# The transposed input in memory by token tile: stores in rows of 8 KB, loads in pieces of 512 bytes

## The chip, the cores and the metric

The kernel runs on one core of one Trainium2 chip. The metric is the device time of one execution in microseconds, as the median of several runs. The engines are TensorE (PE, with its weight loads PEld), VectorE (DVE), ScalarE (ACT), GpSimd (POOL) and SyncE (SP, which here only issues transfers).

## What is computed

One inference step of a decoder with two layers, over 1024 new prompt tokens and 8 sample tokens, all 2048 wide and in float32. The first layer is recurrent: normalise x, multiply by `w_in` into u and a gate, a convolution over four tokens, two block-diagonal gates, a scan over time, and a projection. Around it stands a residual with a norm of its own, and this sum is where the transposed input is needed a second time:

```
out = y @ w_out
x1  = x + rmsnorm(out, g_post)
```

The second layer is attention over a window of 128 tokens with 8 key heads, gated and projected in the same way, and again `x1 + rmsnorm(out, g_post)`. Besides the two outputs, the convolution rows, the hidden state and the new keys and values are returned.

## The kernel before

All products are taken with the width on the partitions and the tokens on the free axis: 16 tiles of 128 x 1032 (1024 prompt tokens and 8 samples). Each float32 operand is split into a high and a low part, and three products stand for one. x arrives with the tokens on the partitions, so PE turns it first.

**The opening** (PE `turn_x` L502; ACT L876 to L890; VectorE L1287 to L1297) goes over nine token tiles, eight of 128 tokens and one of 8. For each tile PE makes 16 transposes, ACT copies them out of PSUM into one of two buffers `st` (L883), and VectorE multiplies them by the norm's weight and splits them (one L1291, sixteen L1295). ACT also stores the tile from `st` to `x_t` in memory (L889). It may fill a buffer again when VectorE has finished the tile before last but one (semaphore `x_lo`, L879) and the store from this buffer has landed (`xt_out`, L880).

`x_t` is laid out `(16, 128, 1032)`: width tile, partition, token. A token tile of 128 tokens is therefore stored as 16 pieces of 512 bytes per partition. It is read twice, for the sum x1.

**The first output projection** (out = y @ w_out) has two passes over the 16 chunks of 128 output columns. The first pass takes the tokens 0 to 639, the second 640 to 1031. Every chunk needs four quarters of weights, 256 KB each. SP loads a quarter into `raw` when POOL has finished the quarter that lay there (L298). In the second pass ACT makes the high part (`split_hi`, L974), POOL the low part (L468), and PE multiplies (L645). ACT runs through one fixed order: for chunk m it splits the four quarters of chunk m + 1, then reads chunk m out of PSUM and stores it to `o_t` (`out_read`, L976 to L993), and after the chunks -1, 1, 3 and 5 it issues loads for four width tiles of `o_t` and of x, tokens 0 to 639 (`head_loads`, L1010; the numbers in `LOAD_AT`). From chunk 3 on the tiles of x1 are formed: VectorE (L1495, L1496, L1508), ACT (`x1_tile`, L1024), and a store of the finished tile to `x1_t` (L1038).

**The tail of x1**: while the last chunk is multiplied, SP issues the same loads for the tokens 640 to 1031, one quarter of the width after the other (L350 to L357). VectorE then forms the 16 tiles (L1499, L1500, L1508), ACT stores them to `x1_t`, and a slot is used again after four tiles, when its store has landed (L1491). PE begins the second layer with the tokens 0 to 639 meanwhile (`opening`, L680).

SP issues into one queue (q1 in the profile), ACT into another (q10), and both feed the same 16 DMA engines. The profile leaves out numbers in names, so that `x_t` there is both x_t and x1_t: L889, the first four loads of L1015 and the loads of L356 are x_t; L1038, L405 and the last four of L1015 are x1_t, which the second projection uses in the same way.

Of the kernel before, what the change touches and what calls it, by code (L numbers as in the profile page):

```python
# [21 lines left out]
P = 128  # L22
D = 2048
SEQ = 1024
NB = 8
NT = SEQ + NB
GROUPS = 3
TG = NT // GROUPS
KT = D // P
QK = 4  # L30
# [47 lines left out]
def program(nc, t, ctx):  # L78
# [3 lines left out]
    def dram(name, shape):  # L82
        return nc.dram_tensor(name, shape, F32, kind="Internal").ap()
# [2 lines left out]
        return ctx.enter_context(nc.semaphore(name))  # L86


    x_t = dram("x_t", (KT, P, NT))
    y_t = dram("y_t", (KT, P, NT))  # L90
    o_t = dram("o_t", (KT, P, NT))
    x1_t = dram("x1_t", (KT, P, NT))
# [4 lines left out]
    land = xsp[:, :, :, :].bitcast(F32)  # L97
# [22 lines left out]
    st = sb("st", [P, 2, KT, P], where=z)  # L120
# [142 lines left out]
    def _(sp):  # L263
# [86 lines left out]
        for kq in range(NQ):  # L350

            sp.wait_ge(S["w_used"], Q_B - NQ + kq + 1 + CREDIT)
            for m in range(2):
                sp.wait_ge(S[f"o_out{m}"], 16 + 16 * (O_ITERS + kq * 2 + 2))
            for half, src in ((1, x_t), (0, o_t)):
                sp.dma_start(land[:, kq * QK:kq * QK + QK, half, RA:NT], src[kq * QK:kq * QK + QK, :, RA:NT].rearrange("k p n -> p k n"))\  # L356
                    .then_inc(LAND[kq], 16)  # L357

        def group(i, first):
            b = i * 40 + W_B  # L360
# [496 lines left out]
    def _(act):  # L857
# [18 lines left out]
        for n in range(9):  # L876
            w = P if n < 8 else NB
            if n >= 2:
                act.wait_ge(S["x_lo"], n - 1)  # L879
                act.wait_ge(S[f"xt_out{n % 2}"], 16 * (n // 2))  # L880
            for j in range(NQ):
                act.wait_ge(S["x_turned"], n * NQ + j + 2)
                act.activation(st[:, n % 2, j * QK:(j + 1) * QK, 0:w],  # L883
                               ps[:, 4 + j, 0:QK * P].rearrange("p (k c) -> p k c", k=QK)[:, :, 0:w], ACT.Copy)\
                    .then_inc(S["x_staged"], 1)
            xt = xr[0:w, n % 3, :]
            act.activation(xt, xt, ACT.Square, accum_out=sxs[0:w, 0, n:n + 1]).then_inc(S["x_squared"], 1)
            act.wait_ge(S["x_staged"], (n + 1) * NQ)
            act.dma_start(x_t[:, :, n * P:n * P + w].rearrange("k p c -> p k c"), st[:, n % 2, :, 0:w])\  # L889
                .then_inc(S[f"xt_out{n % 2}"], 16)  # L890

        act.wait_ge(S["bias_sb"], 1)
# [20 lines left out]
        def restage(loaded, cols, quarters, tiles=QK):  # L913

            for kq in quarters:
                act.wait_ge(LAND[kq], loaded)
                for k in range(kq * QK, kq * QK + tiles):
                    act.activation(xsp[:, k, 0, 0:cols], land[:, k, 1, 0:cols], ACT.Copy).then_inc(S["stage_hi"], 1)
# [91 lines left out]
        def head_loads(kq, done, x):  # L1010

            for m in range(2):
                act.wait_ge(S[f"o_out{m}"], 16 + 16 * (done // 2 + kq * 2 + 2))
            for half, src in ((0, o_t), (1, x)):
                act.dma_start(land[:, kq * QK:kq * QK + QK, half, 0:RA], src[kq * QK:kq * QK + QK, :, 0:RA].rearrange("k p n -> p k n"))\  # L1015
                    .then_inc(LAND[kq], 16)

        def roots(done, places):

# [37 lines left out]
        for j in range(NQ):  # L1057
            split_hi(RAW_O1B, Q_O1B, 0, j)
        out_read(C_O1, 0, KT - 1, HEAD)
        head_loads(0, 0, x_t)  # L1060
        for m in range(KT):
            for j in range(NQ):
                if m < KT - 1:
                    split_hi(RAW_O1B, Q_O1B, m + 1, j)
                if j == 1:
                    for k in range(KT):
                        if X1_AT[k] == m:
                            x1_tile(k, k)
            out_read(C_O1, 0, m + KT, TAIL)
            if m == 0:  # L1070
                roots(2, [ps[:, X0 + g, 0:HALF] for g in range(2)])
            if m == KT - 2:
                roots(4, [rstd[:, at:at + w] for at, w in HEAD])
            if m in LOAD_AT:
                head_loads(LOAD_AT[m], 0, x_t)
        roots(6, [ps[:, 3, 0:RB]])
        for k in range(KT):
            x1_tile(k, k + KT)
# [92 lines left out]
        def attention(i, last):  # L1171
            todo = [(16, 0, lambda: keys_values(i))]
            todo += [(72, 0, lambda: sample_keys(i)), (73, 1, lambda: sample_new_key(i)), (75, 1, lambda: sample_turned(i)),
                     (77, 0.5, lambda: sample_new_value(i)), (77, 1, lambda: sample_exp(i)), (79, 1, lambda: sample_probs(i))]
            for j in range(4):
                at = ATT_AT[j] * 8
                for b in range(NBLK):
                    todo.append((at + b + 3, 0.5, lambda j=j, b=b: output_low(i, j, b)))
                    todo.append((at + b + 2, 1, lambda j=j, b=b: turned(i, j, b)))
                    todo.append((at + b, 2, lambda j=j, b=b: exps(i, j, b)))  # L1180
                g = G_CHUNK[j]
                todo.append((g * 8 + (9.7 if g in ATT_AT else 8), 3, lambda j=j, g=g: gate_tanh(gb, i * 4 + j + 2 * A_ITERS, g % 2, B_COLS)))
                if not last or j < 2:
                    todo.append((g * 8 + 12, 0, lambda j=j: store_y(i, j)))
            if last:
                for kq, at in enumerate((79.5, 81, 83)):
                    todo.append((at, 4, lambda kq=kq: restage(96, SEQ, (kq,))))
                todo.append((85, 4, lambda: restage(96, SEQ, (3,), 2)))
                todo.append((85, 5, lambda: last_tiles(i)))
            for _, _, f in sorted(todo, key=lambda x: x[:2]):  # L1190
                f()
# [61 lines left out]
    def _(dve):  # L1253
# [100 lines left out]
        def restage(before, cols, quarters, tiles=QK):  # L1354

            for n, kq in enumerate(quarters):
                for k in range(kq * QK, kq * QK + tiles):
                    dve.wait_ge(S["stage_hi"], before + n * QK + k % QK + 1)
                    dve.tensor_tensor(xsp[:, k, 1, 0:cols], land[:, k, 1, 0:cols], xsp[:, k, 0, 0:cols].bitcast(F32), ALU.subtract)\  # L1359
                        .then_inc(S["stage_used"], 1)  # L1360
# [124 lines left out]
        def x1_tile(k, n):  # L1485

            at, w = (0, RA) if n < KT else (RA, RB)
            x1 = fin[:, (k % 4) * RA:(k % 4) * RA + w]
            o, x = land[:, k, 0, at:at + w], land[:, k, 1, at:at + w]
            dve.wait_ge(LAND[k // QK], 48 if n < KT else 80)  # L1490
            dve.wait_ge(S[f"x1_out{k % 4}"], n // 4 * 16 + 16)  # L1491
            if n:
                dve.wait_ge(S["x1_ready"], n)
            if n < KT:
                own.link(dve.tensor_tensor(ps[:, 1:3, 0:HALF], halves(o), ps[:, X0:X0 + 2, 0:HALF], ALU.mult))  # L1495
                dve.scalar_tensor_tensor(out=halves(x1), in0=ps[:, 1:3, 0:HALF], scalar=prm[:, k, R_GPOST:R_GPOST + 1], in1=halves(x),  # L1496
                                         op0=ALU.mult, op1=ALU.add).then_inc(S["x1_ready"], 1)
            else:
                own.link(dve.tensor_tensor(ps[:, 4, 0:w], o, ps[:, 3, 0:w], ALU.mult))  # L1499
                dve.scalar_tensor_tensor(out=x1, in0=ps[:, 4, 0:w], scalar=prm[:, k, R_GPOST:R_GPOST + 1], in1=x,  # L1500
                                         op0=ALU.mult, op1=ALU.add).then_inc(S["x1_ready"], 1)
# [216 lines left out]
        def final(k, n, at, w, landed):  # L1718

            slot = fin[:, (k % 6) * RA:(k % 6) * RA + w]  # L1720
            dve.wait_ge(LAND[k // QK], landed)
            if n >= 6:
                dve.wait_ge(S["fin_turned"], n - 5)
            own.link(dve.tensor_tensor(slot, land[:, k, 0, 0:w], rstd[:, at:at + w], ALU.mult))
            dve.scalar_tensor_tensor(out=slot, in0=slot, scalar=prm[:, k, R_BPOST:R_BPOST + 1], in1=land[:, k, 1, 0:w],
                                     op0=ALU.mult, op1=ALU.add).then_inc(S["fin_ready"], 1)

        first_pass(C_O2, 2 * KT)
        for m in range(KT):
            add_squares(C_O2, 2 * KT, m + KT, m % 2, TAIL)  # L1730
            if m == 0:
                inverse_root((S["norm_mm"], 4), 8, [(rstd[:, at:at + w], ps[:, X0 + g, 0:w]) for g, (at, w) in enumerate(HEAD)])\
                    .then_inc(S["rstd_ready"], 1)
                dve.wait_ge(S["rstd_ready"], 4)
            for k in range(KT):
                if FIN_AT[k] == m + 1:
                    final(k, k, 0, RA, 128)
        dve.wait_ge(S["o_sq"], 4 * KT + 2)
        dve.sem_inc(S["acc_ready"], 1)
        inverse_root((S["norm_mm"], 5), 10, [(rstd[:, RA:NT], ps[:, X0, 0:RB])]).then_inc(S["rstd_ready"], 1)  # L1740
        dve.wait_ge(S["rstd_ready"], 5)
        for k in range(KT):
            final(k, k + KT, RA, RB, 160)


# [21 lines left out]
```

## Time and profile before

| | |
|---|---|
| median of 3 runs | 2889.92 us (2883.73 to 2893.32) |
| the profiled execution | 2882.63 us, span 2880.6 us |
| PE busy | 2782.2 us, 97% of the span |
| VectorE, ACT, POOL busy | 1251.2, 797.2, 1416.5 us |
| granted PE clock, mean | 0.986 of full speed |
| transfers | 277.35 MB, 386508 packets, 96 GB/s over the span |
| stores of x_t | 8 of 1024 KB and one of 64 KB, 9.0 us to landing (median of the 8) |
| loads of x_t and x1_t by ACT | 8 of 1280 KB, 10.8 us to landing |
| loads of x_t and x1_t by SP | 8 of 784 KB, 6.8 us to landing |

PE is the engine that is busy nearly all the time. What happens beside it matters only where PE waits, so stretches in which PE is idle are read in order of time: which engine or transfer it was that came last there. The idle time of an engine that PE does not wait for costs nothing.

### The profile page before, as it was taken

How to read it: one execution, taken by the hardware profiler on the slowest of the kernel's cores; microseconds unless marked ns; L12 is line 12 of the kernel's file. 1: busy time of each engine (PE TensorE's matmuls, PEld its weight loads, DVE VectorE, ACT ScalarE, POOL GpSimd, SP SyncE). 2: the span in 40 equal slices, each digit the busy share in tenths (PEclk: the TensorE clock that was granted, in tenths of full speed). 3: DMA queues.
4: the chain of work that ended last, by engine and by line, in shares of the span. 5: the costliest groups of instructions: out<-in, count | busy, mean ns of one | idle time of the engine just before them, and what ended most of it. 6: DMA issues, size and time to landing. Idle time of an engine off the chain costs nothing.

```text
span 2880.6 us, 51251 instructions
## 1 busy us (share of the span) xinstructions
PE 2782.2 (97%) x17620; PEld 2683.8 (93%) x17620; DVE 1251.2 (43%) x2900; ACT 797.2 (28%) x1856; POOL 1416.5 (49%) x2117
## 2 busy tenths in 40 slices
PE   5999999999999999899999999999999999999997
PEld 4999999999998999898899989998999899899996
DVE  8444354354347101563755165506541655400234
ACT  4123123213314102542422042204320332300343
POOL 1344354354446554566455645554555444455552
PEclk8999999999999999999999999999999999999998
DMA  8321121112124335872111211211121112433676
GB/s 272 101 64 45 60 62 62 40 62 69 40 66 159 106 96 166 262 245 82 39 50 58 62 41 49 60 58 38 48 65 58 38 48 96 135 96 99 199 243 211
DMA packets 386508, 277.35 MB, mean 96 GB/s; under 512 B 16248, under 2 KB 363705, under 8 KB 385209
## 3 DMA queue, kind: packets, MB, share of 16 engines
q1 hardware_dynamic: 310602, 187.84, 21.7%
q10 hardware_dynamic: 75720, 87.18, 9.0%
q8 instruction: 98, 1.61, 0.2%
q14 instruction: 88, 0.72, 0.1%
HBM read 217.19 MB, written 62.10 MB: 97 GB/s over the span
## 4 chain that ended last, share of the span: by engine, by line
PE 87%; DVE 7%; DMA 3%; issue 2%; ACT 1%; POOL 1%; SPq 0%; ACTq 0%; DVEq 0%; POOLq 0%
PE ps L548 54%; PE ps L645 20%; PE ps L587 3%; PE ps L715 2%; PE ps L741 2%; PE ps L728 2%; PE ps L631 2%; DVE xsp L1295 1%; DMA raw<-in_a_w_out 1%; DVE xsp L1359 1%; DVE xsp L1291 1%; ACT pt L1123 1%; DMA out_y_prompt<-stg 1%; DVE q L1590 0%; POOL wsp L468 0%
## 5 line engine op out<-in xcount | busy, mean ns | idle before, releaser
L548 PE MATMUL ps<-xsp,wsp 128*128 128x344 f32 (+2 forms) x10080 | 1642.3, 321 | 4.0 <-POOL wsp L442 2.2
L548 PEld LDWEIGHTS ps<-xsp,wsp 128*128 128x128 f32 x10080 | 1585.9, 188 | 44.1 <-issue 39.8
L645 PE MATMUL ps<-xsp,wsp 128*128 128x320 f32 (+1 forms) x4032 | 649.7, 323 | 9.9 <-POOL wsp L468 9.9
L645 PEld LDWEIGHTS ps<-xsp,wsp 128*128 128x128 f32 x4032 | 642.3, 189 | 12.4 <-POOL wsp L468 11.9
L430 POOL CAST wsp<-raw 128x512 fp32r<-128x512 f32 x272 | 223.4, 821 | 682.4 <-PE ps L548 361.6
L435 POOL TENSOR_SCALAR raw<-raw,prm 128x128 f32<-128x128 f32 x640 | 234.0, 383 | 486.4 <-PE ps L548 471.7
L432 POOL TENSOR_TENSOR wsp<-raw,wsp 128x512 fp32r<-128x512 f32 x272 | 408.0, 1500 | 50.5 <-POOL wsp L430 50.5
L1455 DVE TENSOR_TENSOR acc<-acc,stg 128x640 f32<-128x640 f32 (+1 forms) x64 | 73.7, 1151 | 527.7 <-ACT stg L989 265.8
L468 POOL TENSOR_TENSOR wsp<-raw,wsp 128x512 fp32r<-128x512 f32 x128 | 171.7, 1354 | 142.7 <-ACT wsp L974 142.5
L442 POOL TENSOR_TENSOR wsp<-raw,wsp 128x512 fp32r<-128x512 f32 x160 | 207.3, 1296 | 29.3 <-POOL wsp L439 29.3
L439 POOL TENSOR_SCALAR wsp<-raw 128x128 fp32r<-128x128 f32 x640 | 174.6, 299 | 31.2 <-POOL raw L435 31.2
L1110 ACT ACTIVATE mx<-mx 128x2 f32<-128x2 f32 x128 | 26.1, 204 | 450.6 <-DVE mx L1569 450.6
L1113 ACT ACTIVATE pp<-pp,mx 128x256 f32<-128x256 f32 (+1 forms) x256 | 122.9, 481 | 0.0
L974 ACT ACTIVATE wsp<-raw 128x512 fp32r<-128x512 f32 x128 | 79.2, 630 | 148.1 <-PE ps L645 87.3
L1597 DVE TENSOR_TENSOR ptl<-ps,pt 128x512 fp32r<-128x512 f32 (+1 forms) x128 | 84.0, 656 | 61.0 <-ACT pt L1123 60.7
L631 PE MATMUL ps<-xsp,wsp 128*128 128x320 f32 x576 | 93.5, 325 | 12.7 <-DVE xsp L1708 6.1
L631 PEld LDWEIGHTS ps<-xsp,wsp 128*128 128x128 f32 x576 | 90.3, 200 | 15.5 <-issue 8.6
L1563 DVE CUSTOM_DVE_ANT_0 pp<-ps,bb 128x256 f32<-128x256 f32 (+1 forms) x256 | 93.1, 401 | 26.3 <-PE ps L715 26.3
L904 ACT ACTIVATE csp<-cv 128x688 fp32r<-128x688 f32 x24 | 17.7, 769 | 300.2 <-DVE cv L1381 300.2
L587 PE MATMUL ps<-csp,wsp 128*128 128x344 f32 x576 | 98.5, 320 | 0.0
L1333 DVE TENSOR_TENSOR u<-ps,rstd 128x344 f32<-128x344 f32 x72 | 32.7, 509 | 145.9 <-PE ps L548 145.5
L587 PEld LDWEIGHTS ps<-csp,wsp 128*128 128x128 f32 x576 | 92.1, 188 | 0.0
(203 smaller groups left out, 2418.0 us busy)
## 6 DMA issues: line engine op xcount, KB each, us to landing
raw<-in_a_w_in SPq DMA_DIRECT2D x128, 256.0 KB, 2.8
raw<-in_a_w_out SPq DMA_DIRECT2D x128, 256.0 KB, 2.8
raw<-in_b_w_qg SPq DMA_DIRECT2D x128, 256.0 KB, 2.8
raw<-in_b_w_out SPq DMA_DIRECT2D x128, 256.0 KB, 2.8
o_t<-stg ACTq DMA_DIRECT2D x32, 320.0 KB, 2.2
xsp<-o_t ACTq DMA_DIRECT2D x8, 1280.0 KB, 6.7
xsp<-x_t ACTq DMA_DIRECT2D x8, 1280.0 KB, 10.8
xr<-in_x_prompt SPq DMA_DIRECT2D x8, 1024.0 KB, 8.0
```

The costliest lines, as they stand in the source:

```text
L430: pool.tensor_copy(hi, w).then_inc(S["w_hi"], 1)
L432: pool.tensor_tensor(lo, w, hi.bitcast(F32), ALU.subtract).then_inc(S["w_split"], 1)
L435: op = pool.tensor_scalar(w[:, k], w[:, k], prm[:, k0 + k, gain:gain + 1], 1.0, ALU.mult, ALU.mult)
L439: op = pool.tensor_scalar(hi[:, k], w[:, k], 1.0, 1.0, ALU.mult, ALU.mult)
L442: pool.tensor_tensor(lo, w, hi.bitcast(F32), ALU.subtract).then_inc(S["w_split"], 1)
L468: pool.tensor_tensor(wsp[:, j, 1], raw[:, j], wsp[:, j, 0].bitcast(F32), ALU.subtract).then_inc(S["w_split"], 1)
L548: return pe.matmul(ps[:, b0 + g, 0:w], wsp[:, slots[j], wh, k, :], xsp[:, kk, xh, at:at + w], start=(j == 0 and k == 0 and n == 0), stop=( ...
L587: op = pe.matmul(ps[:, X0 + gate, 0:TG], w, csp[:, g % 2, xh, k, :], start=(k == 0 and n == 0), stop=(k == 1 and n == 2))
L631: op = pe.matmul(ps[:, FIRST_BANK[c] + g, 0:w], wsp[:, n % NQ, wh, k, :], xsp[:, kq * QK + k, xh, at:at + w], start=(kq == 0 and k == 0 an ...
L645: op = pe.matmul(ps[:, b0 + g, 0:w], wsp[:, j, wh, k, :], xsp[:, j * QK + k, xh, at:at + w], start=(j == 0 and k == 0 and n == 0), stop=(j ...
L1113: op = act.activation(s, s, ACT.Exp, bias=mx[:, 1, hf:hf + 1], accum_out=mx[:, 4, hf:hf + 1])
L1563: op = dve.tensor_tensor_reduce(pp[:, b % 2, hf, lo:2 * BLK], ps[:, bank + hf, lo:2 * BLK], bb[:, j % 2, hf, lo:2 * BLK], 1.0, NEG, ALU.ad ...
```

## The change

`x_t` is laid out `(9, 128, 16, 128)`: token tile, partition, width tile, token in the tile. The store of a token tile of 128 tokens writes 8 KB per partition in one piece. A load of four width tiles then takes one issue per token tile: five for the tokens 0 to 639, in which a partition receives four pieces of 512 bytes each, and four for the tokens 640 to 1031 (three of that kind, and one with pieces of 32 bytes for the 8 samples). The loads of `o_t` and of `x1_t` stay as they are. Since each load counts 16 on the semaphores `land_in`, the values that are waited for behind them grow.

```diff
-    x_t = dram("x_t", (KT, P, NT))
+    x_t = dram("x_t", (9, P, KT, P))
...
-            for half, src in ((1, x_t), (0, o_t)):
-                sp.dma_start(land[:, kq * QK:kq * QK + QK, half, RA:NT], src[kq * QK:kq * QK + QK, :, RA:NT].rearrange("k p n -> p k n"))\
-                    .then_inc(LAND[kq], 16)
+            k4 = slice(kq * QK, kq * QK + QK)
+            for n in range(RA // P, 9):
+                w = P if n < 8 else NB
+                sp.dma_start(land[:, k4, 1, n * P:n * P + w], x_t[n, :, k4, 0:w]).then_inc(LAND[kq], 16)
+            sp.dma_start(land[:, k4, 0, RA:NT], o_t[k4, :, RA:NT].rearrange("k p n -> p k n")).then_inc(LAND[kq], 16)
...
-            act.dma_start(x_t[:, :, n * P:n * P + w].rearrange("k p c -> p k c"), st[:, n % 2, :, 0:w])\
+            act.dma_start(x_t[n, :, :, 0:w], st[:, n % 2, :, 0:w])\
                 .then_inc(S[f"xt_out{n % 2}"], 16)
...
-            for half, src in ((0, o_t), (1, x)):
-                act.dma_start(land[:, kq * QK:kq * QK + QK, half, 0:RA], src[kq * QK:kq * QK + QK, :, 0:RA].rearrange("k p n -> p k n"))\
-                    .then_inc(LAND[kq], 16)
+            k4 = slice(kq * QK, kq * QK + QK)
+            act.dma_start(land[:, k4, 0, 0:RA], o_t[k4, :, 0:RA].rearrange("k p n -> p k n")).then_inc(LAND[kq], 16)
+            if x is None:
+                for n in range(RA // P):
+                    act.dma_start(land[:, k4, 1, n * P:(n + 1) * P], x_t[n, :, k4, :]).then_inc(LAND[kq], 16)
+            else:
+                act.dma_start(land[:, k4, 1, 0:RA], x[k4, :, 0:RA].rearrange("k p n -> p k n")).then_inc(LAND[kq], 16)
...
-            dve.wait_ge(LAND[k // QK], 48 if n < KT else 80)
+            dve.wait_ge(LAND[k // QK], 112 if n < KT else 192)
```

On ACT, in the second pass of the first output projection, this is the stretch from the splits for chunk 2 to those for chunk 3, with the load after chunk 1 between them. Before (`wsp` is the split weight, `stg` the chunk read out, `xsp` the place that the loads fill):

```order
L974 ACTIVATE wsp<-raw 128x512 x4
L988 ACTIVATE stg<-ps 128x392
L989 ACTIVATE stg<-ps 128x392
L993 DMA o_t<-stg 128x392
L1015 DMA xsp<-o_t 128x4x640
L1015 DMA xsp<-x_t 128x4x640
L974 ACTIVATE wsp<-raw 128x512 x4
```

The same stretch of ACT after the change, where the lines stand two further down:

```order
L976 ACTIVATE wsp<-raw 128x512 x4
L990 ACTIVATE stg<-ps 128x392
L991 ACTIVATE stg<-ps 128x392
L995 DMA o_t<-stg 128x392
L1017 DMA xsp<-o_t 128x4x640
L1020 DMA xsp<-x_t 128x4x128 x5
L976 ACTIVATE wsp<-raw 128x512 x4
```

One issue for x has become five, all of them ahead of the next splits. On SP, the loads for the tail of x1 are, before, these pairs, of which there are four:

```order
L356 DMA xsp<-x_t 128x4x392
L356 DMA xsp<-o_t 128x4x392
L356 DMA xsp<-x_t 128x4x392
L356 DMA xsp<-o_t 128x4x392
L356 DMA xsp<-x_t 128x4x392
```

and after the change:

```order
L358 DMA xsp<-x_t 128x4x128 x3
L358 DMA xsp<-x_t 128x4x8
L359 DMA xsp<-o_t 128x4x392
L358 DMA xsp<-x_t 128x4x128 x3
L358 DMA xsp<-x_t 128x4x8
L359 DMA xsp<-o_t 128x4x392
```

Here the load of `o_t` has moved behind four issues where it stood behind one.

## Rows read from the trace of the kernel before

**Rows 1.** Page, chain that ended last: share of the span by engine.
```profile
PE 87%; DVE 7%; DMA 3%; issue 2%; ACT 1%; POOL 1%; SPq 0%; ACTq 0%; DVEq 0%; POOLq 0%
```

**Rows 2.** Order of time, opening: start us, us, engine, line, [idle before <- what ended it].
```profile
27.87 9.61 DVE L1295 SCALAR_TENSOR_TENSOR xsp<-st,prm,xsp 128x128 fp32r<-128x128 f32 x16
...
39.23 2.06 ACT L883 ACTIVATE st<-ps 128x512 f32<-128x512 f32 x4 [9.62 <-DMA x_t<-st]
39.72 4.29 DVE L1295 SCALAR_TENSOR_TENSOR xsp<-st,prm,xsp 128x128 fp32r<-128x128 f32 x16
```

**Rows 3.** Stretch 26 to 76: us, busy PE, PEld, DVE, ACT, POOL, clock, DMA share, GB/s.
```profile
26.00:76.00 50.00, 31.89 (x192) 30.22 (x192) 49.75 (x117) 24.89 (x41) 8.57 (x8) 0.79 0.97 290
```

**Rows 4.** DMA queues, 1147 to 1153 us: packets, MB, share of 16 engines.
```profile
q10 hardware_dynamic: 766, 1.92, 82.8%
q1 hardware_dynamic: 744, 0.37, 21.0%
```

**Rows 5.** DMA queues, 1125 to 1200 us, and loads issued: count, KB, us to landing.
```profile
q10 hardware_dynamic: 6096, 13.99, 51.7%
q1 hardware_dynamic: 14104, 7.01, 32.7%
...
xsp<-o_t ACTq DMA_DIRECT2D x4, 1280.0 KB, 7.3
```

**Rows 6.** Order of time, second pass of the first output projection.
```profile
1127.90 1.15 ACT L974 ACTIVATE wsp<-raw 128x512 fp32r<-128x512 f32 x2 [2.61 <-DMA o_t<-stg]
...
1132.54 12.79 PE L645 MATMUL ps<-xsp,wsp 128*128 128x392 f32 x69
...
1143.99 0.70 ACTq L1015 DMA_DIRECT2D xsp<-x_t  x1
1144.80 0.63 ACT L974 ACTIVATE wsp<-raw 128x512 fp32r<-128x512 f32 x1 [1.74 <-issue]
1145.60 2.54 POOL L468 TENSOR_TENSOR wsp<-raw,wsp 128x512 fp32r<-128x512 f32 x2 [1.04 <-ACT wsp L974]
...
1158.00 6.73 PE L645 MATMUL ps<-xsp,wsp 128*128 128x392 f32 x36 [1.37 <-POOL wsp L468]
...
1165.34 11.01 PE L645 MATMUL ps<-xsp,wsp 128*128 128x392 f32 x60 [0.61 <-POOL wsp L468]
...
1166.71 1.16 ACT L974 ACTIVATE wsp<-raw 128x512 fp32r<-128x512 f32 x2 [1.60 <-issue]
...
1178.16 8.27 PE L645 MATMUL ps<-xsp,wsp 128*128 128x392 f32 x36 [1.81 <-POOL wsp L468]
...
1187.71 11.01 PE L645 MATMUL ps<-xsp,wsp 128*128 128x392 f32 x60 [1.29 <-POOL wsp L468]
...
1189.09 1.16 ACT L974 ACTIVATE wsp<-raw 128x512 fp32r<-128x512 f32 x2 [1.59 <-issue]
...
1200.55 1.69 PE L645 MATMUL ps<-xsp,wsp 128*128 128x392 f32 x8 [1.83 <-POOL wsp L468]
```

**Rows 7.** Waits, 1130 to 1270 us: us in total, times, longest us.
```profile
PE ps L645 <- POOL wsp L468: 9.9, 6, 3.0
```

**Rows 8.** Order of time, SP's last six loads (first, fifth and sixth).
```profile
2831.34 0.37 SPq L405 DMA_DIRECT2D xsp<-x_t  x1
...
2834.62 1.86 SPq L405 DMA_DIRECT2D xsp<-x_t  x1
2836.54 1.90 SPq L405 DMA_DIRECT2D xsp<-o_t  x1
```

**Rows 9.** DMA queue of SP, 2831 to 2838.44 us.
```profile
q1 hardware_dynamic: 1700, 2.05, 77.0%
```

**Rows 10.** DMA issues, whole span: count, KB, us to landing.
```profile
ident<-in_ident SPq DMA_DIRECT2D x1, 64.0 KB, 1.9
```

**Rows 11.** Stretch 1270 to 1294 us, columns as in rows 3.
```profile
1270.00:1294.00 24.00, 23.90 (x143) 22.16 (x142) 17.24 (x20) 6.47 (x15) 15.43 (x36) 1.00 1.03 351
```

**Rows 12.** Order of time, tail of x1, fifth tile.
```profile
1291.87 0.57 DVE L1499 TENSOR_TENSOR ps<-xsp,ps 128x392 f32<-128x392 f32 x1 [1.25 <-DMA x_t<-stg]
```

More of the change, by code:

```diff
@@ L1059, in _ @@
         out_read(C_O1, 0, KT - 1, HEAD)
-        head_loads(0, 0, x_t)
+        head_loads(0, 0, None)
         for m in range(KT):
@@ L1074, in _ @@
             if m in LOAD_AT:
-                head_loads(LOAD_AT[m], 0, x_t)
+                head_loads(LOAD_AT[m], 0, None)
         roots(6, [ps[:, 3, 0:RB]])
@@ L1186, in attention @@
                 for kq, at in enumerate((79.5, 81, 83)):
-                    todo.append((at, 4, lambda kq=kq: restage(96, SEQ, (kq,))))
-                todo.append((85, 4, lambda: restage(96, SEQ, (3,), 2)))
+                    todo.append((at, 4, lambda kq=kq: restage(208, SEQ, (kq,))))
+                todo.append((85, 4, lambda: restage(208, SEQ, (3,), 2)))
                 todo.append((85, 5, lambda: last_tiles(i)))
@@ L1736, in _ @@
                 if FIN_AT[k] == m + 1:
-                    final(k, k, 0, RA, 128)
+                    final(k, k, 0, RA, 240)
         dve.wait_ge(S["o_sq"], 4 * KT + 2)
@@ L1742, in _ @@
         for k in range(KT):
-            final(k, k + KT, RA, RB, 160)
+            final(k, k + KT, RA, RB, 272)
 _OUTS = [("y_prompt", (1, SEQ, D)), ("y_sample", (NB, 1, D)), ("prompt_conv", (1, 1, 3, D)), ("prompt_h", (1, 1, D)),
```

## Prediction

> **What bounds the kernel now.** I read the chain that ended last first, because it says which engine a microsecond has to be taken from: matmuls on PE hold 87% of it, VectorE 7%, transfers 3% [rows 1]. The change touches transfers only, so it can cost or save time at three places: the opening, where x is turned and stored; the second pass of the first output projection, where ACT loads the pieces for the sum x1 = x + norm(o); and the last columns of x1, loaded by SP. For each of them I read the order of time, then the transfers of that stretch.
>
> In the opening ACT waits 9.62 us for the store of tile 1, which looks like the price of 512-byte rows. But the pieces of VectorE follow one another without a gap: its sixteen L1295 of tile 1 run from 27.87 to 37.48, those of tile 2 from 39.72, and only tile 2's L1291 lies between [rows 2]. From 26 to 76 us it is busy 49.75 of 50.00 us, while PE works 31.89 [rows 3]. The reader is to see that the opening is as long as VectorE's list, not as long as the stores.
>
> In the second pass every chunk (48 matmuls) takes four weight quarters of 256 KB through SP's queue (q1), and four times ACT's queue (q10) brings 2 x 1280 KB beside them. Where both queues have work, they move the same number of packets, not of bytes: 766 against 744 [rows 4]. A packet of q10 took 101.8 ns (51.7% of 16 engines over 75 us, 6096 packets of 2295 B), one of q1 27.8 ns (14104 of 497 B) [rows 5]. So weights ordered just after a large load come late, ACT waits for them before it splits them, and PE then stands idle for 9.9 us in 6 places [rows 7].
>
> **The change part by part.** The sum is made against the profiled execution, 2882.63 us, of which the span is 2880.6. That is 7.3 us under the median of the runs, 2889.92; I add the result to the median.
>
> Stores of x (ACT, nine, in the opening): the rows of 512 B become rows of 8 KB. ACT's wait for them may fall from 9.62 us to nothing, but VectorE is what the next tile waits for: it ends tile 1 at 37.48, and ACT starts tile 3 at 39.23, so 1.75 us is all that ACT could move up, and VectorE has tile 2 to do in that time [rows 2]. Gain 0; a loss is excluded because fewer packets share the engines with the x loads, which come well ahead of VectorE anyway. If VectorE were not the cover, the 9.62 us would be the prize (a rival below).
>
> Loads of x for the first 640 columns (ACT, four times): one issue becomes five, each with 128 x 4 pieces of 512 B. In transfer time 512 packets of 2560 B (2560/2295 x 101.8 = 113.5 ns, over 16 engines 3.6 us) become 2560 packets of 512 B (28.6 ns, 4.6 us): 1.0 us more per load, and the data are first used three chunks or more later, so this is hidden. The Trainium skill, "DMA: Bandwidth & Descriptors", section Specifications, puts the line rate at 512 B and above. By it the 1.0 us would be nothing; the rows say 22.5 GB/s per engine for q10's packets and 17.9 for 512 B. With the rule the sum below would be 0.7 us lower.
>
> What I do not take as hidden is ACT itself. An issue costs it up to 0.70 us today (L1015 in [rows 6]). At the end of the kernel SP issues six loads of 32 descriptors per engine one behind the other; the first takes 0.37 us, the fifth and sixth hold it for 1.86 and 1.90 us [rows 8]. By the end of the sixth 1700 packets of 512 and 1568 B with 2.05 MB had moved [rows 9]; that makes some 1117 of the larger, 70 per engine, so 192 - 70 = 122 were outstanding. I read this as a queue that takes about 125 descriptors per engine and holds the issuer above that. A changed load is 32 for o_t plus 5 x 32 for x, with 8 of the store just before it: 200. The last piece is accepted when some 72 have gone, which is the store, o_t and the first piece of x. o_t lands 7.3 us after its issue [rows 5], its last packet leaves between 5.4 and 7.3 us (1.9 us is what the 64 KB of ident took to land on an idle machine, nearly all of it fixed [rows 10]), and the first piece needs 32 x 28.6 to 57 ns, 0.9 to 1.8 us. ACT is free 6.3 to 9.1 us after the first issue instead of 1.1: 5.2 to 8.0 later. From below the bound is 1.5 us, four further issues of 0.37 that nothing holds [rows 8]. I take 6, since the weights that were ordered earlier run out while ACT is held, and o_t then goes faster.
>
> Behind ACT's issues stands L974, the high part of the next weight quarter, behind it POOL's low part (it starts 0.8 us after L974 and takes 1.27), behind that PE. The slack of that quarter today, with 2.2 us of PE per quarter (11.01 us for 60 matmuls is 0.18 each, 12 to a quarter) [rows 6]:
> - load 0: L974 at 1127.90, ready 1130.0, PE comes to it at 1132.54: slack 2.5.
> - load 1: L974 at 1144.80, POOL from 1145.60, ready 1146.9; PE comes two chunks or 17.6 us after 1132.54, at 1150.1: slack 3.2.
> - load 2: L974 at 1166.71, ready 1168.8; PE is two quarters into its stretch from 1165.34, at 1169.7: slack 0.9.
> - load 3: L974 at 1189.09, ready 1191.2; PE at 1187.71 + 4.4: slack 0.9.
>
> New stalls of PE: 3.5 + 2.8 + 5.1 + 5.1 = 16.5 us. What goes in return: while ACT is held, the weights that are late today arrive, and small x packets give q1 more turns. The waits behind late quarters (1.37 at 1158.00, 1.81 at 1178.16, 1.83 at 1200.55) fall away: 5.0 [rows 6]. Of the other 4.9 of the 9.9 us, which lie behind the x1 tiles on ACT, I let half go: 2.4. Net +9.1 us. Bounds: with 1.5 us of holding, 1.2 of new stalls against at most 9.9 of old ones, -8.7; with 8.0 and nothing given back, 5.5 + 4.8 + 7.1 + 7.1 = +24.5.
>
> Loads for the last 392 columns (SP, four times): one issue for x becomes four. x goes from 32 packets of 1568 B per engine (70 ns in proportion, 2.2 us) to 96 of 512 B (2.7 us) and 32 of 32 B, so the queue is busy 0.5 to 1 us longer per load. The engines are already full from 1270 to 1294 us (share 1.03) [rows 11]. VectorE comes to its fifth tile, the first that needs the second load, only at 1291.87, 22 us after the stretch began [rows 12]; there is room. What has none is the store of each x1 tile, whose slot the fourth tile after it waits for: VectorE stood 1.25 us before that fifth tile for it. I take +1; bounds -1.25 (small packets let the stores through) and +4 (four rounds of slots, 1 us each). SP itself is held longer, and behind it stand the next four weight quarters, which PE wants only when the tiles are done.
>
> The larger wait counts, the renamed reads and the later loads of x1_t (still two issues) cost nothing. Sum: 9.1 + 1 = +10.1 us: 2893 for the profiled execution, 2900 on the median.
>
> **The rivals.**
> - ACT is not held. For it: with 72 descriptors in its queue today the second issue takes only 0.70 us, and the limit is read from SP alone. The Trainium skill, the same page, section "Issuing engines are not separate DMA queues", says that the time an issuer needs is usually small beside the transfer; by that rule this case is the right one. Against it: the 1.90 us. It decides if the five pieces together hold ACT under 2.5 us. Then 1.2 of new stalls stand against the 5.0 of late quarters: -4, 2886, no slower than before.
> - ACT is held at the upper end and nothing is given back, because each x1 tile on ACT is now late too: +25, 2915. For it: slack is only 0.9 us at loads 2 and 3. Against it: late weights are waited for anyway.
> - The opening follows the stores after all, for which the 9.62 us speak and VectorE's 49.75 of 50 us speaks against. That takes 9.6 off: about 2890 with ACT held, 2876 without.
>
> **How the numbers follow.** Forecast 0.58, ACT not held 0.25, upper end 0.12, opening 0.05. A measurement of this kernel tells 0.3% (8.7 us) from no change, so slower begins at 2898.6. The forecast, with its own range of 2890 to 2909, lies mostly above: 0.34 slower, 0.24 same. Not held: 0.22 same, 0.03 faster. Upper end: 0.12 slower. Opening: 0.03 same, 0.02 faster. Together slower 0.46, same 0.49, faster 0.05. The range of 2884 to 2914 leaves out the lower part of the unheld case and the upper half of the 25 us.
>
> **What would show it.** Right: in the second pass the fourth and fifth x issues on ACT take over 1.5 us, the next L974 comes 5 us or more after the first, and PE waits for POOL near all four loads, some 19 us in all (16.5 and the 2.5 that stay) in place of 9.9; VectorE's list in the opening is as long as before. Wrong: every issue stays under 0.7 us; or late weights remain beside held issues; or VectorE gets gaps in the opening, or a shorter list.

## The result and the profile after

| | before | after |
|---|---|---|
| median of 20 runs each, same chip | 2887.81 us | 2896.31 us |
| ratio | 1 | 1.0024 [1.0017, 1.0031] |
| profiled execution / its span | 2882.63 / 2880.6 us | 2899.20 / 2897.4 us |
| granted PE clock, mean | 0.986 | 0.982 |
| the second pass, from PE's sum ahead of it to PE's sum at its end (L654, after L656) | 1131.70 to 1266.34: 134.6 us | 1134.70 to 1274.93: 140.2 us |

The change costs 0.24%, which is 6.9 us of 2887.8 (4.9 to 9.0); the two medians lie 8.5 us apart. One of the 20 runs after took 3079.92 us at a granted clock of 0.841, and the ratio leaves it out as a slow run. The forecast was +10.1, just above the interval. The two profiles lie 16.6 us apart, which is more than the medians, because the profiled execution of before is 5.2 us under its median and that of after 2.9 over. Of the 16.8 us between their spans, 3.0 lie ahead of the second pass and 7.6 behind the tail of x1, in stretches that the change doesn't touch. Such stretches differ between the kernels below too: in one that keeps the old layout and the old loads (ACT delayed 2.9 us) the pass begins 3.1 us later than before. So one profile each settles no single microsecond, and only the stretches that the change touches are compared below.

The chain that ended last has lost its transfers and gained issues on ACT, against 3% DMA and 0% ACTq in [rows 1]:

```profile
PE 87%; DVE 7%; issue 1%; ACT 1%; DMA 1%; ACTq 1%; POOL 0%; SPq 0%; DVEq 0%; POOLq 0%
```

**The opening.** VectorE's and ACT's rows in order of time (start us, us, engine, line, [idle before <- what ended it]); L1301, L1297 and L885 answer to L1295, L1291 and L883 of [rows 2]:

```profile
28.40 9.61 DVE L1301 SCALAR_TENSOR_TENSOR xsp<-st,prm,xsp 128x128 fp32r<-128x128 f32 x16
37.93 2.28 DVE L1297 TENSOR_TENSOR xsp<-st,prm 128x2048 fp32r<-128x2048 f32 x1
40.25 4.29 DVE L1301 SCALAR_TENSOR_TENSOR xsp<-st,prm,xsp 128x128 fp32r<-128x128 f32 x16
```

```profile
38.04 2.06 ACT L885 ACTIVATE st<-ps 128x512 f32<-128x512 f32 x4 [7.90 <-DVE xsp L1301]
```

ACT no longer waits for a store; it waits 7.90 us for VectorE. VectorE's list is as long as before: from its first L1297 at 19.54 to the end of its last L1301 at 79.70 it is 60.2 us, before from 19.01 to 79.21 also 60.2. The same stretch as [rows 3]:

```profile
26.00:76.00 50.00, 31.04 (x192) 29.37 (x192) 49.75 (x116) 25.57 (x41) 10.01 (x8) 0.83 0.75 280
```

VectorE is busy 49.75 of 50 us again, while the share of time in which the DMA engines are busy fell from 0.97 to 0.75. Nothing waited for what was saved there.

**The second pass.** ACT in order of time; L1017 is the o_t load, L1020 the five x pieces, L976 the high part of the next weight quarter:

```profile
1128.76 1.28 ACTq L1017 DMA_DIRECT2D xsp<-o_t  x1
1130.08 6.34 ACTq L1020 DMA_DIRECT2D xsp<-x_t  x5
1136.51 2.19 ACT L976 ACTIVATE wsp<-raw 128x512 fp32r<-128x512 f32 x4 [8.22 <-issue]
...
1149.56 0.40 ACTq L1017 DMA_DIRECT2D xsp<-o_t  x1
1149.99 5.95 ACTq L1020 DMA_DIRECT2D xsp<-x_t  x5
1156.04 2.23 ACT L976 ACTIVATE wsp<-raw 128x512 fp32r<-128x512 f32 x4 [6.96 <-issue]
...
1170.06 0.40 ACTq L1017 DMA_DIRECT2D xsp<-o_t  x1
1170.49 7.38 ACTq L1020 DMA_DIRECT2D xsp<-x_t  x5
1177.97 0.63 ACT L976 ACTIVATE wsp<-raw 128x512 fp32r<-128x512 f32 x1 [8.38 <-issue]
...
1193.07 0.39 ACTq L1017 DMA_DIRECT2D xsp<-o_t  x1
1193.49 7.95 ACTq L1020 DMA_DIRECT2D xsp<-x_t  x5
1201.54 0.63 ACT L976 ACTIVATE wsp<-raw 128x512 fp32r<-128x512 f32 x1 [8.94 <-issue]
```

Each time ACT is held for 6 to 8 us by its own five issues, and the split behind them starts only then. PE over the whole pass:

```profile
1138.73 17.46 PE L647 MATMUL ps<-xsp,wsp 128*128 128x392 f32 x96 [2.80 <-POOL wsp L470]
1158.26 17.47 PE L647 MATMUL ps<-xsp,wsp 128*128 128x392 f32 x96 [2.06 <-POOL wsp L470]
1180.19 19.52 PE L647 MATMUL ps<-xsp,wsp 128*128 128x392 f32 x96 [4.46 <-POOL wsp L470]
1203.76 71.32 PE L647 MATMUL ps<-xsp,wsp 128*128 128x392 f32 x384 [4.05 <-POOL wsp L470]
```

Where [rows 6] has waits of 0.6 to 3 us spread over the pass, there are now exactly four, one behind each load, 13.4 us in all against 9.9 in 6 places [rows 7]. And two of the four stretches are slow as matmuls: 312 undisturbed ones take 56.22 us (in four of the kernels below), which is 17.30 for 96 and 69.19 for 384; here 19.52 and 71.32 stand, 2.2 and 2.1 us more. The rows of short stretches behind the fourth wait say why (columns as in [rows 3], the last but two is the granted clock):

```profile
1202.00:1204.00 2.00, 0.24 (x1) 0.27 (x2) 0.00 (x0) 2.00 (x5) 1.65 (x2) 0.50 1.15 290
1204.00:1206.00 2.00, 2.00 (x7) 2.00 (x8) 0.23 (x1) 1.74 (x4) 2.00 (x2) 0.50 1.06 341
1206.00:1208.00 2.00, 2.00 (x8) 2.00 (x7) 1.97 (x3) 0.00 (x0) 1.65 (x2) 0.50 0.96 294
1208.00:1210.00 2.00, 2.00 (x12) 2.00 (x11) 2.00 (x4) 0.63 (x1) 1.07 (x1) 0.84 0.76 228
1210.00:1212.00 2.00, 2.00 (x13) 2.00 (x12) 1.36 (x3) 1.41 (x3) 0.81 (x2) 1.00 0.24 60
```

After PE stood still for 4.05 us, the granted clock is 0.50, the level of 1.2 GHz, and it is back at 2.4 GHz only between 1208 and 1210. In 2 us at 0.50 seven or eight matmuls pass, at 1.00 thirteen. Behind the third wait (4.46 us) it is 0.50 too, from 1180 to 1184; behind the first two it is 1.00.

So of the 5.6 us that the pass is longer in these two profiles, 3.5 are waits (13.4 - 9.9). The other 2.1 are the matmuls themselves: the two slow stretches take 4.3 us more than undisturbed, before there is one, the 8.27 us for 36 matmuls in [rows 6] that take 6.49 undisturbed, 1.8 more; and the many short waits of before each cost some 0.2 us more behind them (6.73 for 36).

**The transfers** from 1125 to 1200 us, as in [rows 5]:

```profile
q10 hardware_dynamic: 11828, 12.30, 53.0%
q1 hardware_dynamic: 13584, 6.75, 31.7%
...
xsp<-o_t ACTq DMA_DIRECT2D x4, 1280.0 KB, 7.2
xsp<-x_t ACTq DMA_DIRECT2D x20, 256.0 KB, 7.9
```

The packets of ACT's queue nearly doubled at about the same share, and VectorE waits for none of the loads. The data of the load are not late; the engine that ordered them is. ACT's waits for weight quarters, which were 28.6 us in 12 places between 1100 and 1300 us, are 6.2 us in 4.

**The tail.** VectorE's fifth tile of the last columns, which answers to [rows 12]:

```profile
1300.63 0.57 DVE L1505 TENSOR_TENSOR ps<-xsp,ps 128x392 f32<-128x392 f32 x1 [1.43 <-DMA x_t<-stg]
```

It starts 25.7 us after the second pass ended, before 25.5. From the pass's end to the first matmul of the next layer it is 49.3 us (1274.93 to 1324.20), before 48.6 (1266.34 to 1314.99). The kernels below bear this difference out: the six that read the tail from the old layout take 48.4 to 48.7 us, the two that read it from the new one 49.2 and 49.8.

### The profile page after: what moved, and what is told of

It reads as the page before. It is cut to its first block, busy times and chain, and to the rows that moved or that the text cites. A ratio compares the mean times of both kernels' runs of the same rounds, so it can differ in the third digit from the quotient of the medians.

```text
span 2897.4 us, 51279 instructions
## 1 busy us (share of the span) xinstructions
PE 2791.5 (96%) x17620; PEld 2692.9 (93%) x17620; DVE 1255.3 (43%) x2900; ACT 796.1 (27%) x1856; POOL 1417.8 (49%) x2117
## 4 chain that ended last, share of the span: by engine, by line
PE 87%; DVE 7%; issue 1%; ACT 1%; DMA 1%; ACTq 1%; POOL 0%; SPq 0%; DVEq 0%; POOLq 0%
PE ps L550 53%; PE ps L647 21%; PE ps L589 3%; PE ps L717 2%; PE ps L743 2%; PE ps L730 2%; PE ps L633 2%; DVE xsp L1301 1%; DVE xsp L1365 1%; ACTq L1020 1%; DVE xsp L1297 1%; ACT pt L1129 1%; DVE q L1596 1%; DMA out_y_prompt<-stg 1%; DMA x_t<-stg 0%
## 5 line engine op out<-in xcount | busy, mean ns | idle before, releaser
L444 POOL TENSOR_TENSOR wsp<-raw,wsp 128x512 fp32r<-128x512 f32 x160 | 207.1, 1294 | 29.3 <-POOL wsp L441 29.3
L976 ACT ACTIVATE wsp<-raw 128x512 fp32r<-128x512 f32 x128 | 78.8, 629 | 166.5 <-PE ps L647 105.1
```

Of the source, the lines that this page charges most:

```text
L444: pool.tensor_tensor(lo, w, hi.bitcast(F32), ALU.subtract).then_inc(S["w_split"], 1)
```

## The experiments

All of them but the second, which is about the tail, change only how ACT issues the loads in the second pass, or what it does behind them. The first four ran beside runs of the kernel before of 2886.26 us median, the other four beside 2887.68. "Held" is the time that the x issues of one load took ACT, least and most of the four loads. "PE waits" is TensorE behind GpSimd's half of the split between 1100 and 1300 us. The pass is measured as in the table above. The last three columns are from one profile each, and the second experiment shows how far they vary by themselves.

| kernel | ratio | held, us | PE waits, us | pass, us |
|---|---|---|---|---|
| before | 1 | 0.6 to 0.7 | 9.9 in 6 | 134.6 |
| after | 1.0024 [1.0017, 1.0031] | 6.0 to 8.0 | 13.4 in 4 | 140.2 |
| five pieces, old layout | 1.0024 [1.0014, 1.0034] | 6.1 to 8.7 | 13.3 in 4 | 141.2 |
| new layout for tail only | 1.0009 [0.9999, 1.0018] | as before | 6.6 in 4 | 131.5 |
| three of the pieces later | 0.9987 [0.9979, 0.9996] | 1.2 (two), 5.3 to 6.3 (all five) | 5.2 in 5 | 129.4 |
| ACT delayed 2.9 us | 0.9991 [0.9982, 1.0000] | as before | 6.0 in 6 | 130.9 |
| ACT delayed 7.5 us | 1.0046 [1.0029, 1.0063] | as before | 17.2 in 4 | 148.0 |
| x load one chunk later | 0.9968 [0.9957, 0.9978] | 0.4 to 1.2 (one) | 2.5 in 2 | 125.4 |
| all five pieces later | 0.9972 [0.9962, 0.9982] | 0.4 to 1.1 (each), 2.1 to 3.0 (all five) | 5.1 in 4 | 127.8 |
| five issues, large rows | 0.9994 [0.9983, 1.0004] | 2.4 to 3.2 | 9.2 in 8 | 134.6 |

**Five pieces with the old layout.** Stores and tail as before; only ACT's x load is cut.

```diff
+                for n in range(RA // P):
+                    act.dma_start(land[:, k4, 1, n * P:(n + 1) * P], x_t[k4, :, n * P:(n + 1) * P].rearrange("k p n -> p k n")).then_inc(LAND[kq], 16)
```

> Old layout of x_t, old stores, old loads for the tail; only ACT's load of x for the tokens 0 to 639 goes out as five issues with pieces of 512 bytes, as in the changed kernel. If the loss comes from ACT being held at the full queue in the second pass: ACT is held 6 to 8 us at each of the four loads, PE waits some 15 us for POOL there (9.9 before), and the kernel is 5 to 8 us slower than before (ratio 1.0017 to 1.0028), like the changed kernel. If the stores in rows of 8 KB or the tail loads on SP were the cause: no difference to before (ratio 0.9995 to 1.0005).

Measured: the same ratio as the change. The hold and the waits are there without the new layout:

```profile
1127.63 6.14 ACTq L1018 DMA_DIRECT2D xsp<-x_t  x5
...
1191.34 8.65 ACTq L1018 DMA_DIRECT2D xsp<-x_t  x5
```

```profile
PE ps L645 <- POOL wsp L468: 13.3, 4, 4.8
```

So neither the 8 KB stores nor the pieces in the tail make a difference between these two kernels that the runs can tell from nothing, with intervals of 2 to 3 us on either side; ACT's load alone gives the loss.

**The new layout for the tail only.** Tiles 0 to 4 are stored and loaded as before, tiles 5 to 8 in the new layout, which SP reads in four pieces.

```diff
-    x_t = dram("x_t", (9, P, KT, P))
+    x_t = dram("x_t", (KT, P, NT))
+    x_l = dram("x_l", (4, P, KT, P))
```

> The new layout only for the token tiles 5 to 8, which SP loads in four issues per quarter; the tiles 0 to 4 and ACT's loads as before. Held ACT as the cause: second pass as before (PE waits about 10 us for POOL), tail of x1 within 1.5 us of before, ratio 0.999 to 1.0007. If the tail loads were the cause: the x1 tiles start or proceed later, 5 to 7 us in all, ratio 1.0017 or more.

Measured: 1.0009, an interval that reaches from no change to +0.18%. In the profile the tail takes 49.8 us (1263.49 to 1313.30) against 48.6, so +1.2. The ratio doesn't contradict a cost of about 1 us and can't prove it.

PE's waits in the second pass were expected to be about 10 us, as before. They are not:

```profile
PE ps L648 <- POOL wsp L471: 6.6, 4, 1.8
```

The splits and loads of this pass are those of the kernel before, and yet its waits are 6.6 us in place of 9.9 and the pass is 131.5 us in place of 134.6. So the same program gives waits and passes that lie 3 us apart from one profile to the next, and smaller differences in these two columns say little. What does stand out are four waits of 2.06 to 4.75 us, one behind each load: of the ten profiles, only the three in which ACT comes over 5 us late to the next splits have them.

**Three of the five pieces later.** The changed kernel; o_t and two pieces are issued at the load point, the other three behind the splits that follow, one each.

```diff
-                for n in range(RA // P):
+                for n in range(2):
...
+                late.extend((kq, n) for n in range(2, RA // P))
...
+                late_load()
```

> The changed kernel, but at each load ACT issues only o_t and two pieces of x at once (104 descriptors per engine with the store); the other three pieces go out one by one behind the next three splits. Held ACT as the cause: no issue over 1 us or so, the stalls of 2 to 4.5 us at the four loads go, and because small pieces give the weights more turns PE waits less than before, 4 to 8 us in place of 9.9: 0 to 4 us faster than before (ratio 0.9985 to 1.0), 6 to 11 us faster than the changed kernel. If small pieces or more packets were the cause, wherever they are issued: still about 1.002.

Measured: 0.9987, faster than before. Packets, bytes, stores and tail are those of the change; only the places of three issues differ. The expectation that no issue takes over 1 us or so failed. The five pieces hold ACT for 6.3, 6.2, 5.7 and 5.3 us at the four loads, not much less than the 6.3, 6.0, 7.4 and 8.0 of the change, and single later ones take up to 2.87 us, such as this one at the fourth load:

```profile
1186.07 1.15 ACTq L1027 DMA_DIRECT2D xsp<-x_t  x2
...
1187.33 2.69 ACTq L1017 DMA_DIRECT2D xsp<-x_t  x1
```

The two pieces just behind o_t (32 + 64 descriptors) go through at 0.6 us each; the third, a split later, has to wait. So what was taken away is not the hold but its place: the next split now comes behind two pieces, each of the following ones behind one more, and PE needs a new quarter only every 2.2 us.

**ACT delayed, first try.** The kernel before, with 30 copies of one column behind each load.

```diff
+            for n in range(30):
+                act.activation(idle[:, kq * 30 + n:kq * 30 + n + 1], ident[:, 0:1], ACT.Copy)
```

> The kernel before, with 30 one-column copies on ACT (some 6 us) behind each of the four loads of the second pass; no transfer changes. Held ACT as the cause: PE waits 2 to 5 us near each load, some 13 to 16 us in all in place of 9.9, and the kernel is 3 to 8 us slower than before (ratio 1.001 to 1.003). If ACT has the time and it is the transfers that cost: ratio 1.000.

Measured: 0.9991, and the experiment missed its aim. The 30 copies took 2.91 us, 0.097 each, since they follow one another without a wait. 2.9 us is about the slack that PE has behind a load, so it shows only that a split that is late by no more than the slack costs nothing that can be measured.

**ACT delayed, second try.** The kernel before, with 32 copies per load in which each waits for the one ahead of it.

```diff
+            for n in range(32):
+                act.activation(idle[:], ident[:, 0:1], ACT.Copy).then_inc(S["idle"], 1)
+                act.wait_ge(S["idle"], kq * 32 + n + 1)
```

> The kernel before, its loads, layout and descriptors untouched; only, behind each of the four loads ScalarE makes a chain of 32 one-column copies in which each waits for the one before. In a first try 30 such copies that did not wait took 2.9 us in all; with the wait I expect 0.15 to 0.25 us each, so 5 to 8 us per load. Theory (what costs is that ScalarE comes late to the next splits, whatever holds it): TensorE stands 2 to 5 us behind GpSimd's half of the split after each of the loads, 10 to 16 us in all against 9.9 before, the second pass is 4 to 8 us longer and the ratio is 1.001 to 1.003. Rival (what costs is the traffic or the form of the 512-byte pieces, not the hold): the waits stay at 6 to 10 us and the ratio is 1.000 within 0.001.

Measured: 1.0046, more than expected. ACT at the second load, then PE over the pass:

```profile
1150.89 0.60 ACTq L1016 DMA_DIRECT2D xsp<-x_t  x1
1151.55 7.48 ACT L1021 ACTIVATE idle<-ident 128x1 f32<-128x1 f32 x32 [1.56 <-issue]
1159.05 2.19 ACT L975 ACTIVATE wsp<-raw 128x512 fp32r<-128x512 f32 x4
```

```profile
1138.10 19.01 PE L646 MATMUL ps<-xsp,wsp 128*128 128x392 f32 x96 [4.50 <-POOL wsp L469]
1161.27 19.71 PE L646 MATMUL ps<-xsp,wsp 128*128 128x392 f32 x96 [4.17 <-POOL wsp L469]
1185.26 19.64 PE L646 MATMUL ps<-xsp,wsp 128*128 128x392 f32 x96 [4.28 <-POOL wsp L469]
1209.19 71.33 PE L646 MATMUL ps<-xsp,wsp 128*128 128x392 f32 x384 [4.29 <-POOL wsp L469]
```

With the old layout, the old issues and the old packets, a late ACT alone makes the picture of the change: four waits and no others. The delay is 7.5 us at every load where the change holds ACT 6.0 to 8.0, and all four waits are over 4 us. Here all four stretches behind them are slow, by 1.7, 2.4, 2.3 and 2.1 us over 17.30 or 69.19. The pass is 13.4 us longer, of which only 7.3 are waits. The expectation was too low because it left out the clock, and because the waits came out above its 10 to 16 us. The small waits of before are gone here without any small piece, and so are ACT's waits for weight quarters (none is left between 1100 and 1300 us): while ACT is late, for whatever reason, the quarters arrive.

**The x load one chunk later.** The kernel before; at each load point ACT issues o_t alone, and the x load one chunk later.

```diff
-        head_loads(0, 0, x_t)
+        head_loads(0, 0, x_t, (0,))
...
+            if m - 1 in LOAD_AT:
+                head_loads(LOAD_AT[m - 1], 0, x_t, (1,))
```

> The kernel before, its layout and descriptors untouched; only, at each of the four places ScalarE issues the o_t load alone and the x_t load one column chunk later (two issues of one load each instead of two at once). Theory (the queue takes about two loads' halves at once and holds the issuer for the rest; split in time, neither load holds ScalarE, and the weights that SyncE fetches beside them share the engines with 32 descriptors each at a time): no issue over 1 us, the waits of TensorE for GpSimd's half fall from 9.9 to 4 to 6 us, the second pass is 2 to 5 us shorter, ratio 0.998 to 0.9995. Rival (the time of before has no such reserve, and what spreading gave was chance): ratio 1.000 within 0.0005.

Measured: 0.9968, 9.2 us under before, more than expected, and the lowest median of the kernels here (2879.17 us). PE has two waits left, and its clock, the last column but two, is 1.00 over the pass:

```profile
1133.80 43.47 PE L645 MATMUL ps<-xsp,wsp 128*128 128x392 f32 x240
1178.00 22.49 PE L645 MATMUL ps<-xsp,wsp 128*128 128x392 f32 x120 [0.73 <-POOL wsp L468]
```

```profile
1130.00:1260.00 130.00, 127.43 (x702) 125.28 (x701) 72.07 (x82) 68.54 (x122) 80.35 (x60) 1.00 0.84 260
```

The same stretch has a clock of 0.99 before and 0.95 after. ACT's waits for weights fell from 28.6 to 16.8 us. That two loads at once cost some microseconds before is shown by the ratio. How many of them are waits is not: 2.5 us stand against 9.9 in the profile of before and against 6.6 in the second experiment, where the loads go out as before. One issue of the eight took 1.24 us where under 1 was expected. The Trainium skill, "DMA: Bandwidth & Descriptors", section "Rules for kernel authors", advises to issue a transfer early and to wait for it late; here the later issue is the faster one. That the early one delays the weights of another queue is the reading that ACT's shorter waits for weights suggest; in the second experiment they are 23.3 us, so chance has a part in that fall too.

**All five pieces later.** The new layout for tiles 0 to 4, each load's five pieces behind the next five splits, the tail as before.

```diff
+                act.dma_start(land[:, kq * QK:kq * QK + QK, 1, n * P:(n + 1) * P], x_t[n, :, kq * QK:kq * QK + QK, :]).then_inc(LAND[kq], 16)
...
+                late.extend((kq, n) for n in range(RA // P))
...
+                late_load()
```

> The new layout for token tiles 0 to 4 only; the five 512-byte pieces of a load are issued one after each of the next five splits, beside the o_t load alone at the load point; token tiles 5 to 8 keep the old rows and SyncE's one load in the tail. Theory (the pieces cost nothing once no issue holds ScalarE): no issue over 1 us, waits of TensorE for GpSimd's half 3 to 6 us, second pass 4 to 6 us shorter than before, tail as before (48.6 us within 0.3), ratio 0.998 to 0.9987, not behind the version that spreads three of five pieces (0.9987). Rival (512-byte pieces hold ScalarE whenever the queue still has descriptors of o_t): single issues of 1.5 to 3 us remain, ratio 0.9985 to 0.9995.

Measured: 0.9972, somewhat more than expected. The durations of its twenty x issues in ns (least, median, most):

```profile
L1016 ACTq DMA_DIRECT2D xsp<-x_t x20: 366/398/1127, 1130.1 to 1197.8; - x20
```

Two exceed the 1 us of the expectation (1.08 and 1.13 us), none is long. An issue of the same 512 descriptors that took up to 3.23 us in the change takes 0.4 here, so it is not making the descriptors that holds ACT; what differs is how many earlier ones are still in the queue. The tail takes 48.4 us, as expected. The 512-byte pieces are all there, and beside the version of large rows one chunk later the intervals overlap: pieces of 512 bytes cost nothing that can be measured, once no issue holds ACT.

**Five issues with large rows.** The kernel before; the x load is cut by width tile instead of token tile, so that there are five issues per load as in the change, but the 64 descriptors per engine of before.

```diff
+                for k in range(kq * QK, kq * QK + QK):
+                    act.dma_start(land[:, k, 1, 0:RA], x_t[k, :, 0:RA]).then_inc(LAND[kq], 16)
```

> The kernel before with its layout; only, ScalarE's x_t load is made of four issues, one for each of the four width tiles, each of rows of 2,560 bytes: five issues per load as in the change, but the 64 descriptors per engine of before. Theory (what holds ScalarE is the number of descriptors that the queue has to take, about 125 at a time): no issue over 0.7 us, the five together 2.5 us, 1 to 1.5 us more than the two of before, waits of TensorE for GpSimd's half 6 to 11 us, ratio 1.000 within 0.001. Rival (what holds ScalarE is the number of issues): the five issues take 5 to 8 us together as in the change, the waits are 12 to 16 us and the ratio is 1.0015 to 1.003.

Measured: 0.9994, no difference from before. First and last load:

```profile
1128.20 3.21 ACTq L1018 DMA_DIRECT2D xsp<-x_t  x4
...
1190.85 2.40 ACTq L1018 DMA_DIRECT2D xsp<-x_t  x4
```

The four issues take 0.6 to 0.8 us each in the mean (one took 1.38, more than the 0.7 expected), against 6 to 8 us for the five of the change. So the number of issues costs some 2 us per load, which PE's slack covers, and the rest of the hold comes with the pieces: five times as many descriptors for the same bytes of x. At equal bytes more descriptors are also smaller ones, so what their number does and what their size does isn't separated here. One issue with all the small pieces, the other half of this comparison, wasn't tried.

## Why the prediction was right

- **Opening, 0.** Right, and for the reason given: ACT's 9.62 us behind a store became 7.90 behind VectorE, and VectorE's list kept its length.
- **Transfer time, +1.0 us per load, hidden.** Right: VectorE waits for no load, and the version with all pieces later carries the same small packets at 0.9972.
- **ACT held 5.2 to 8.0 us longer, taken as 6.** Right. From the first issue of a load to the next split it is 7.75, 6.48, 7.91 and 8.47 us, where before it was 2.14, 1.26, 1.12 and 1.12: 5.6, 5.2, 6.8 and 7.4 longer. The sign given for it was not quite right: the long issues are the third piece (1.4 to 3.2 us) and the fifth (2.3 to 2.7), while the fourth takes 0.6 to 2.0. The reading of a queue that takes about 125 descriptors per engine fits roughly what drained before the last piece was accepted. From 1127 to 1136.41 us ACT's queue moved 1059 packets, 66 per engine; of the 200 of store and load that leaves 134 outstanding. At the second load, from 1148 to 1155.94, it is 889 packets and 144 outstanding. Behind the third pieces of these two loads the same count gives 114 and 117, behind the fourth 140 and 139, so no sharp limit is shown, and an issue can be long without it: the second of the six on SP took 1.27 us with at most 64 descriptors of these loads in its queue. The rule that the rival rested on, from the Trainium skill, "DMA: Bandwidth & Descriptors", section "Issuing engines are not separate DMA queues", that an issuer's time is usually small, does not hold in this case: five issues take 6.0 to 8.0 us, and one piece 7.9 from issue to landing.
- **New stalls of 16.5 us.** Right in kind (one behind each load), too large in size: 2.80, 2.06, 4.46 and 4.05, 13.4 in all, where 3.5, 2.8, 5.1 and 5.1 were forecast. Taking each stall from the longer hold gives the slack that PE really had: 2.8, 3.2, 2.4 and 3.3 us. The forecast's 2.5 and 3.2 at the first two loads were good; its 0.9 and 0.9 at the last two were read from a run in which late quarters had already eaten the slack, and those late quarters are what the change removes. The steady delay bears this out: 7.5 us at each load left waits of 4.50, 4.17, 4.28 and 4.29, which is 3.0 to 3.3 of slack. The sign of "some 19 us" of waits failed with this term: there are 13.4.
- **Given back, 7.4 us.** This term was too small. "Of the other 4.9 of the 9.9 us, which lie behind the x1 tiles on ACT, I let half go": all of it went. After the change no wait is left in the pass but the four. So the waits grew by 3.5 us, not by 9.1; against the 6.6 us of the second experiment they grew by 6.8. Of the two reasons given for it, the delayed ACT shows that the first is enough: the late quarters arrive while ACT is held. That small pieces give SP's queue more turns isn't needed for it.
- **The clock, not in the sum.** Two of the four waits are followed by a lower clock of PE (0.50), before one of six (0.58 and 0.56 from 1178 to 1182); with it the matmuls of the pass take 2.1 us more. It was a term to count: [rows 6] already holds the 8.27 us for 36 matmuls, behind a wait of 1.81, beside 6.73 and 6.70 for 36 elsewhere.
- **Tail, +1.** Right: +0.6 in the profile of after, +1.2 in that of the tail alone, +0.6 with three pieces later; the seven profiles with the old tail lie within 48.4 and 48.7 us. By the runs it is too little to be told from nothing.

By the profiles that is 3.5 of waits, 2.1 of slower matmuls and 0.6 of tail, 6.2 us, against 6.9 (4.9 to 9.0) by the runs. From the forecast's 10.1 it is reached by its own steps: 3.1 less of stalls, 2.5 more given back, 2.1 for the clock that was left out, 0.4 less of tail. The mechanism was right and the size of the two large terms was not; the omitted clock covered part of that. That the sum of the profiles comes within 1 us of the runs is luck: the pass of one and the same program differs by 3 us between two profiles. So the runs carry the loss of 4.9 to 9.0 us, the experiments its cause, and the split of it into terms is good to some 3 us.

The rivals: ACT is held, so "not held" is out. "Nothing given back" is out, since everything was. "The opening follows the stores" is out, as VectorE's list shows. Open is how the loss divides into waits and clock on the average over runs, and why the pass of before varies.

## What to carry to other kernels

- Before cutting a transfer into small rows, count the descriptors that its queue must take at once, and look at what stands behind the issue on the engine that issues it. The cost came not from bytes or packets but from an engine that had work to do and was kept at the door of its queue.
- The cure is to issue less at a time. The same packets, spread behind the next splits, made the loss a gain, even where the issues still held the engine for as long in all. Two large loads at once were already too much in the kernel before: moving one of them a chunk later gave 0.32%, without any change of layout.
- Before a difference of a few microseconds is read from two profiles, look at a profile of a kernel whose stretch is the same: here it differed by 3 us in 135.
- When a wait of some microseconds on TensorE is forecast, add the slower matmuls behind it, taken from a stretch of the same trace at the lower clock.

## What the runs showed of the hardware

- Behind each of the eight longest waits of the second pass (3.80 to 4.75 us; in the kernel after, with five pieces in the old layout, and with ACT delayed 7.5 us) the next matmuls took 1.7 to 2.4 us more than undisturbed ones. Behind shorter ones it was not the same each time: 1.8 us more behind 1.81 in the kernel before and 1.7 more behind 2.18 with five pieces in the old layout (19.01 for 96), but 0.2 more behind 2.80 and 2.06 in the kernel after (17.46 and 17.47 for 96), and nothing behind 2.99 in the kernel before (56.26 for 312).
- Copies of one column on ACT take 0.097 us when they follow one another and 0.23 us (7.48 for 32) when each waits for the one ahead.
- Pieces of 512 bytes, issued one by one behind five splits, and rows of 2560 bytes, issued one chunk later, gave times that can't be told apart (0.9972 and 0.9968), though the smaller packets move their bytes more slowly: from 1125 to 1200 us of the kernel before, those of 497 bytes at 17.9 GB/s per DMA engine and those of 2295 bytes at 22.5.
